# Experts' gather and spread as pairs of rounded matmuls; 24 modulation pieces moved from the experts into the second mixer

## The diff under test

- `htok` (tokens by rows) is kept as a rounded part and a remainder, and so is the experts' result `y`; `pick` and its turned form are made in the rounded type. A gather is 32 rounded matmuls with 128 moving columns in place of 16 plain fp32 ones; a spread is 16 rounded ones with 256 columns in place of 8 plain ones.
- The gathered tokens (`hx_hi`, `hx_low`) have one buffer in place of two, so the gather for the next expert moves from chunk 3 to behind the last w1/w3 unit. ScalarE now copies both halves of `y`, and VectorE takes the remainders after it.
- The 24 modulation pieces of layer 3 leave the experts: 18 stand inside the second mixer's VectorE work (6, 6, 3, 0, 3), 6 between the four banks of its output projection.
- The router's matmuls start with each channel block as it is ready; the exponential of the routing stands ahead of the first three weight roundings; the mixer's second part of the modulation sums (32 matmuls with one column) moves ahead of `mixer1(1)`.

```diff
-        hx_low = [rounded(f"hx_low{i}", [P, KB, P], "arena", 7168 + 2048 * i) for i in range(2)]
+        hx_hi = rounded("hx_hi", [P, KB, P], "arena", 6144)
+        hx_low = rounded("hx_low", [P, KB, P], "arena", 7168)
+        htok_hi = rounded("htok_hi", [P, TB, DM], "arena", 8192)
+        htok_low = rounded("htok_low", [P, TB, DM], "arena", 10240)
+        spread_t = [rounded(f"spread_t{i}", [P, T], "arena", 12288 + T * i)[:, :] for i in range(2)]
+        picks = [rounded(f"pick{i}", [P, TB, P], "arena", 12800 + T * i) for i in range(2)]
         ht_hi = [rounded(f"ht_hi{i}", [P, MOE_WIDE], "gate_w", 1024 * i) for i in range(2)]
         ht_low = [rounded(f"ht_low{i}", [P, MOE_WIDE], "gate_w", 1024 * i + 512) for i in range(2)]
-        y_tok = nc.alloc_sbuf_tensor_at("y_tok", [P, DM], F32, offset=at["gate_rows"])
+        y_hi = rounded("y_hi", [P, DM], "gate_rows")
...
-                need("h_ready", KB)
                 fill(0)
-                for tb in range(TB):
-                    for kb in range(KB):
+                for kb in range(KB):
+                    need("h_ready")
+                    for tb in range(TB):
                         mm(bank[0][:, tb * 8:tb * 8 + 8], h[:, kb, tb * P:(tb + 1) * P], router[:, kb, :],
-                           start=(kb == 0), stop=(kb == KB - 1),
+                           start=(kb == 0 and tb == 0), stop=(kb == KB - 1), shared=True,
                            inc="routing_psum" if tb and kb == KB - 1 else None)
                 assert not owed
...
-
                 def gather(e):
 
                     pe.wait_ge(s["moe_gather_in"], 2 * e + 1)
-                    if e >= 2:
-                        pe.wait_ge(s["moe_added"], 4 * (e - 1))
+                    if e:
+                        pe.wait_ge(s["moe_spread_t"], e)
+                    else:
+                        need("htok_sb", 1)
                     for kb in range(KB):
+                        out = bank[6 + kb // 4][:, (kb % 4) * P:(kb % 4 + 1) * P]
                         for tb in range(TB):
...
-                        pe.wait_ge(s["moe_gather_in"], 2 * (e + 1) + 2)
-                    else:
+                    pe.wait_ge(s["moe_gather_in"], 2 * e + 2)
+                    if e:
                         pe.wait_ge(s["moe_added"], 4 * e)
                     for tb in range(TB):
-                        nc.tensor.transpose(bank[6][:, tb * P:(tb + 1) * P], pick(e)[:, tb, :], ident)
+                        nc.tensor.transpose(bank[6][:, tb * P:(tb + 1) * P], picks[e % 2][:, tb, :].bitcast(F32),
+                                            ident)
                     for tb in range(TB):
-                        mm(bank[6][:, 2 * P:2 * P + 1], pick(e)[:, tb, :], small[:, 64 + 8 * tb + e:65 + 8 * tb + e],
...
 
                 def spread(e, pairs):
 
                     if 0 in pairs:
                         pe.wait_ge(s["moe_spread_t"], e + 1)
-                        pe.wait_ge(s["moe_y"], 2 * (e + 1))
+                        pe.wait_ge(s["moe_y_low"], e + 1)
                     for j in pairs:
                         if j >= 2:
                             pe.wait_ge(s["moe_added"], 4 * e + j - 1)
                         for k in (2 * j, 2 * j + 1):
-                            mm(bank[6 + j % 2][:, (k % 2) * T:(k % 2 + 1) * T], y_tok[:, k * P:(k + 1) * P],
-                               MS["spread_t"][:, (e % 2) * T:(e % 2 + 1) * T], inc="moe_spread" if k % 2 else None)
+                            out = bank[6 + j % 2][:, (k % 2) * T:(k % 2 + 1) * T]
+                            low = y_low[k // 4][:, (k % 4) * P:(k % 4 + 1) * P]
+                            mm(out, y_hi[:, k * P:(k + 1) * P], spread_t[e % 2], stop=False)
+                            mm(out, low, spread_t[e % 2], start=False, inc="moe_spread" if k % 2 else None)
 
...
@@ -1135,12 +1142,12 @@
                     pe.wait_ge(s["moe_hi"], n + 1)
                     for i in range(kbs):
                         kb = part * kbs + i
-                        mm(out[:, 0:width], hx_hi[e % 2][:, kb, :], hi[:, i, :], start=(kb == 0), stop=False)
-                        mm(out[:, 0:width], hx_low[e % 2][:, kb, :], hi[:, i, :], start=False, stop=False)
...
                                 spread(e - 1, (0, 1) if part == 0 else (2, 3))
-                            if c == 3 and w == "w3" and part == 1 and e + 1 < EXPERTS:
+                            if c == 3 and w == "w3" and part == 1:
+                                prepare(e)
+                            if c == MOE_CHUNKS - 1 and w == "w3" and e + 1 < EXPERTS:
                                 gather(e + 1)
-                            if c == 4 and w == "w3" and part == 1:
-                                prepare(e)
                 spread(EXPERTS - 1, range(4))
                 pe.wait_ge(s["moe_added"], 4 * EXPERTS)
...
             start_modulation()
             norm_sum()
+            fill(2)
+            modulation(2, *MOD_PARTS[1])
...
                     need("htok_psum")
-                    func(MS["htok"][:, b * 512:(b + 1) * 512], bank[2 + b][:, :], ACT.Copy)\
+                    func(htok_hi[:, b // 2, (b % 2) * 512:(b % 2 + 1) * 512], bank[2 + b][:, :], ACT.Copy)\
                         .then_inc(s["htok_sb"], 1)
+                need("logits_sb")
+                tell(func(small[:, 48:64], small[:, 48:64], ACT.Exp), "sp_exp")
                 for n in range(3):
                     moe_high(n)
-                need("logits_sb")
-                tell(func(small[:, 48:64], small[:, 48:64], ACT.Exp), "sp_exp")
                 need("route_ready")
...
                                 act.wait_ge(s["units_used"], MOE0 + n + 1)
-                                func(y_tok[:, 0:512], bank[4][:, :], ACT.Copy, scale=small[:, 140 + e:141 + e])\
-                                    .then_inc(s["moe_y"], 1)
+                                for half in range(2):
+                                    func(y_hi[:, half * 512:(half + 1) * 512], bank[4 + half][:, :], ACT.Copy,
+                                         scale=small[:, 140 + e:141 + e]).then_inc(s["moe_y"], 1)
                             continue
                         if w == "w3" and part == (c < MOE_CHUNKS - 1):
...
                             high_turned(q - 1)
-                        if c == 3 and w == "w3" and part == 1 and e + 1 < EXPERTS:
+                        if c == 3 and w == "w3" and part == 1:
+                            prepared(e)
+                        if c == MOE_CHUNKS - 1 and w == "w3" and e + 1 < EXPERTS:
                             gathered(e + 1)
-                        if c == 4 and w == "w3" and part == 1:
-                            prepared(e)
 
...
 
-            late_pieces = iter(range(KB, ADA_PER_LAYER))
-
-            def late(li, count):
-                if li == 0:
-                    for _ in range(count):
-                        ada_piece(next(late_pieces))
+            late_pieces = (iter(range(KB, ADA_PER_LAYER)), iter(range(2 * ADA_PER_LAYER, 3 * ADA_PER_LAYER)))
+
+            def late(li, *counts):
+                for _ in range(counts[li]):
+                    ada_piece(next(late_pieces[li]))
...
                 col = lambda name, i: v[:, PACK1[name] + i:PACK1[name] + i + 1]
                 nc.vector.memset(M1["sc"], 0.0)
-                late(li, 3)
+                late(li, 3, 6)
...
                     dve.sem_inc(bank_free[g], 1)
                 dve.sem_inc(s["u_ready"], 1)
-                late(li, 3)
+                late(li, 3, 6)
...
                 tell(stt(view("kend"), bb, -1.0, bb[:, :, GLA_CHUNK - 1:].to_broadcast([P, 8, GLA_CHUNK]),
                          ALU.mult, ALU.add), "b_ready")
-                late(li, 3)
+                late(li, 3, 3)
...
                 settle(stt(M1["mu"], M1["mu"], 2.0, M1["rec"], ALU.mult, ALU.mult))
                 tell(ts(M1["mu"], M1["mu"], 1e-30, ALU.max), "rgchain_v")
-                late(li, 4)
+                late(li, 4, 0)
...
                     tell(ins, None, b)
                 dve.sem_inc(s["states_sb"], 1)
-                late(li, 3)
+                late(li, 3, 3)
...
                                  M1["silug"][:, head * T:(head + 1) * T], ALU.mult)
                 tell(ins, "ycat_ready")
-                modulation(li, 1, 2)
                 if li == 0:
+                    modulation(0, 1, 2)
                     split_low("w", 0, 0)
-                residual((2, 3, 5, 4), 16, "wout_psum")
-
-            def residual(banks, gate_col, name):
+                residual((2, 3, 5, 4), 16, "wout_psum", (0, 0, 0) if li == 0 else (2, 2, 2))
+                if li == 1:
+                    ada_finish(2)
+
+            def residual(banks, gate_col, name, pieces=(0, 0, 0)):
 
                 for j, b in enumerate(banks):
                     if name:
@@ -2013,6 +2024,8 @@
                     settle(ins)
                     dve.sem_inc(bank_free[b], 1)
```

(81 more changed lines are left out.)

1 line of the change is left out of this document (removed).

## The program it belongs to

```python
def first_block(x, c, ...):
    c_act = jax.nn.silu(c)
    for layer in range(DEPTH):                       # DEPTH = 2
        mod = c_act @ ada_w[layer] + ada_b[layer]    # 1024 x 6144
        sh_m, sc_m, gt_m, sh_f, sc_f, gt_f = [m[:, None, :] for m in jnp.split(mod, 6, axis=-1)]
        h = modulate(rms_norm(x, norm_mix_g[layer]), sh_m, sc_m)
        x = x + gt_m * hybrid_mixer(h, w_in[layer], ...)
        h = modulate(rms_norm(x, norm_ffn_g[layer]), sh_f, sc_f)
        f = swiglu(h, ...) if layer % 2 == 0 else moe_swiglu(h, router_w, moe_w1, moe_w3, moe_w2)
        x = x + gt_f * f

def moe_swiglu(h, router_w, w1, w3, w2):             # N_EXPERTS 8, TOP_K 2, D_FF 2816
    logits = (h @ router_w).astype(jnp.float32)
    top_v, top_i = lax.top_k(logits, TOP_K)
    probs = jax.nn.softmax(top_v, axis=-1)
    gates = jnp.sum(jax.nn.one_hot(top_i, N_EXPERTS, dtype=jnp.float32) * probs[..., None], axis=-2)
    y = jnp.zeros_like(h)
    for e in range(N_EXPERTS):
        y = y + gates[..., e:e + 1] * ((jax.nn.silu(h @ w1[e]) * (h @ w3[e])) @ w2[e])
    return y
```

## Where the time went without the edit

| | before |
|---|---|
| median of 3 runs | 2513.52 us (2510.71 to 2514.4) |
| profiled execution | 2506.21 us, its span 2504.4 us |
| TensorE matmul busy | 2348.2 us (94%) |
| VectorE busy | 1617.1 us (65%) |
| ScalarE busy | 1116.2 us (45%) |
| chain that ended last, TensorE's share | 84% |
| granted TensorE clock, mean | 0.961 |
| moved from HBM | 575.26 MB, 230 GB/s over the span |

### One profiled run, no edit

How to read it: one execution, slowest core, us unless ns; L and a number is a source line. 1 busy time by engine, 2 the same in 40 slices (tenths; PEclk the granted TensorE clock), 3 DMA queues, 4 the chain that set the end, 5 groups by cost and what they waited for, 6 DMA issues and landing times.

```text
span 2504.4 us, 31168 instructions
## 1 busy us (share of the span) xinstructions
PE 2348.2 (94%) x12979; PEld 2032.9 (81%) x12979; DVE 1617.1 (65%) x1720; ACT 1116.2 (45%) x1225; POOL 54.2 (2%) x101
## 2 busy tenths in 40 slices
PE   1989999997999999999999899999899899999997
PEld 1778999786888888888888778778899777788997
DVE  3674777254888989988989733144888531254675
ACT  0233443323766666776767522112544232124553
POOL 1100000000000000000000000000000000000000
PEclk9978999987999999999999989999999999899998
DMA  8762988322999999999999934224688453233551
GB/s 275 279 221 68 352 297 292 118 84 84 357 374 371 377 367 359 378 370 377 362 364 377 335 80 141 85 77 142 219 290 284 123 147 100 69 101 114 189 176 61
DMA packets 338883, 578.38 MB, mean 231 GB/s; under 512 B 48083, under 2 KB 208811, under 8 KB 326451
## 3 DMA queue, kind: packets, MB, share of 16 engines
q1 hardware_dynamic: 324738, 474.65, 55.3%
q0 software_dynamic: 13824, 100.67, 10.3%
q10 hardware_dynamic: 176, 1.02, 0.1%
HBM read 575.26 MB, written 1.05 MB: 230 GB/s over the span
## 4 chain that ended last, share of the span: by engine, by line
PE 84%; DVE 8%; ACT 4%; SPq 2%; issue 1%; DMA 1%; DVEq 0%; ACTq 0%
PE bank L516 82%; DVE w_low L1765 2%; ACT arena L1333 2%; SPq L406 2%; DVE ada_acc L1773 2%; DVE arena L1773 1%; PE bank L1120 1%; ACT w_hi L1333 1%; DMA ring<-in_moe_w 1%; DVE arena L1841 1%; ACT L1333 1%; DVE arena L2153 1%; DVE arena L1765 0%; ACT h L1333 0%; DVE arena L1991 0%
## 5 line engine op out<-in xcount | busy, mean ns | idle before, releaser
L1765 DVE TENSOR_TENSOR w_low<-ring,moe_w_hi 128x2048 fp32r<-128x2048 f32 x264 | 594.8, 2285 | 14.1 <-ACT moe_w_hi L1333 13.9
L1333 ACT ACTIVATE moe_w_hi<-ring 128x2048 fp32r<-128x2048 f32 x264 | 506.2, 1918 | 196.8 <-DMA ring<-in_moe_w 144.0
L516 PE MATMUL bank<-h,ring 128*128 128x256 f32 (+2 forms) x2208 | 515.8, 395 | 25.2 <-ACT h L1333 14.1
L516 PEld LDWEIGHTS bank<-h,ring 128*128 128x128 f32 (+2 forms) x2208 | 425.1, 194 | 104.3 <-issue 19.3
L516 PE MATMUL bank<-moe_w_hi,hx_hi 128*128 128x512 f32 (+1 forms) x768 | 286.8, 380 | 2.0 <-DVE hx_low L1765 2.0
L516 PE MATMUL bank<-h_hi,w_hi 128*128 128x256 f32 x1056 | 267.9, 291 | 18.0 <-ACT h L1333 12.3
L516 PE MATMUL bank<-moe_w_hi,hx_low 128*128 128x512 f32 (+1 forms) x768 | 283.2, 375 | 0.0
L516 PE MATMUL bank<-h_hi,w_low 128*128 128x256 f32 x1056 | 263.2, 285 | 0.0
L1333 ACT ACTIVATE arena<-bank 128x512 f32<-128x512 f32 (+2 forms) x186 | 96.8, 521 | 344.8 <-PE bank L516 312.2
L516 PEld LDWEIGHTS bank<-h_hi,w_hi 128*128 128x128 f32 x1056 | 202.3, 192 | 27.1 <-issue 12.7
L516 PEld LDWEIGHTS bank<-h_hi,w_low 128*128 128x128 f32 x1056 | 204.4, 194 | 0.0
(11 more groups left out here) (167 smaller groups left out, 3304.6 us busy)
## 6 DMA issues: line engine op xcount, KB each, us to landing
ring<-in_moe_w SPq DMA_DIRECT2D x264, 1024.0 KB, 7.2
ada_in<-in_ada_w POOLq DMA_DIRECT2D x96, 1024.0 KB, 7.4
ring<-in_w_in SPq DMA_DIRECT2D x56, 1024.0 KB, 5.4
ring<-in_ffn_w_up SPq DMA_DIRECT2D x44, 1024.0 KB, 6.3
ring<-in_ffn_w SPq DMA_DIRECT2D x33, 1024.0 KB, 6.3
ring<-in_ffn_w_down SPq DMA_DIRECT2D x22, 1024.0 KB, 5.1
ring<-in_w_out SPq DMA_DIRECT2D x16, 1024.0 KB, 5.1
ring<-in_w_br_mla SPq DMA_DIRECT2D x4, 1024.0 KB, 5.1
```

The lines of the kernel that those rows point to most:

```text
L516: ins = nc.tensor.matmul(out, lhsT, rhs, start=start, stop=stop, skip_group_check=shared)
L1333: return nc.scalar.activation(out, in_, f, **kw)
L1765: return nc.vector.tensor_tensor(out, a, b, op)
```

## Forecast, written ahead of the run

The prediction took TensorE, almost without a gap at full clock, to bound the experts. Its terms, -24 - 11 - 4 + 8 + 2 = -29, gave 2485 us; it predicted 2487 us, range 2466 to 2520.

## Measured

Change in run time: -0.35%.

The changed kernel takes 2501.1 us (median of 16 runs) against 2509.3 us for the kernel before on the same chips: ratio 0.9965, 95% interval 0.9951 to 0.9979, so about 8.8 us are gained. One of the 16 runs, 3833.9 us at a granted clock of 0.57, counts in the median and not in the ratio.

A forecast was written before the change was run, and what follows sets the result against it.

The forecast's parts named there:

- 35 us forecast in the experts: In the experts: -24 us from rounded gathers and spreads over eight experts, and -11 us from the ring's transfer waits.
- The gather: In each expert: 32 rounded matmuls with 128 columns take 2.05 us in place of 3.58, 1.5 us less.
- the line drawn through the costs at 256 and 512 columns: For the gather's matmuls: no measured row at 128 columns, so the line gave an estimate of 0.064 us each.
- The way to the other side: Rounded 128-column matmuls take 0.22 us, a gather 7.2 us; about 2525 us; slower by over 0.2% had chance 0.16.
- The spread: In each expert: 16 rounded matmuls of 0.12 us take 1.9 us in place of 3.44, 1.5 us less.
- The two ring waits: On the experts' chain, 8.61 and 9.17 us: most should go with 24 of 288 MB moved out, -11 us.
- The mixer: Second mixer: 24 VectorE passes (56 us) enter; later pieces arrive at the transfers' pace, gate path some 8 us late, +8 us.
- The router: Between the second mixer and the experts: the earlier exponential and the interleaved router bring -4 us.
- The single buffer and the longer way of y: In the experts: one hx buffer, and y going through ScalarE then VectorE, cost +2 us.

The follow-up runs named there:

- run 11: Not a run's label: the words "run 11 us" say that the 32 one-column matmuls, placed ahead of the mixer, take 11 us.

## Looking back

### Why the prediction was right in its direction and wrong in its size

The change was forecast to save 26 us (2487 us); it saves 8.8 (2501.1 us, ratio 0.9965, interval 0.9951 to 0.9979). **The main cause of so small a gain: the move of the modulation pieces earned about 9 us in the experts, and it cost about 10 us in the second mixer, together with the 32 one-column matmuls that moved with it.** And of the 35 us forecast in the experts only these 9 and one more came, as a gather of rounded matmuls is no faster than the plain one (3.58 us both) and the waits for transfers were hardly idle time. With that move alone undone (the 24 pieces and the 32 one-column matmuls back at their old places) the kernel took 2501.3 us, the same time: its experts took 812.2 us in place of 803.3, and its mixer reached the output projection at 549.9 us in place of 560.4. Starts in the mixer are good to some 4 us: three kernels with it unchanged reached that point at 545.4, 546.8 and 549.9 us. What is left of the gain is mostly the router's 6 us.

- **The gather, forecast at -1.5 us an expert, saved nothing.** The first step that failed is the line drawn through the costs at 256 and 512 columns down to 128 (0.064 us). A gather of 32 rounded matmuls took 3.58 us, as the 16 plain ones did, 0.112 us each. By themselves, 192 columns cost 0.119 us, 256 cost 0.123, and a stationary tile of 64 columns with 128 moving ones 0.0625: so at 128 and 192 moving columns the time goes with the stationary tile's columns, and its load is the likely floor. The Trainium skill, page "TensorE: Matmul & The Clock Gate", section "LDWEIGHTS (loading the stationary operand)", says that a load's time goes with the stationary tile's columns, columns / 1.2 ns, which is 107 ns for 128. By that rule an estimate of the gather's floor is 32 x 0.107 = 3.4 us; the trace agrees, with 3.58 us. The way to the other side that the prediction named, 0.22 us a matmul and 2525 us in all, didn't happen either; its terms (+29, -12, -4 and +10) add up to +23, or 2536 us, unless the waits had still given 11.
- **The spread was sized right and paid almost only because of the move.** Forecast -1.5 us an expert, its matmuls shrank by 25.76 - 24.20 = 1.56 us. But before, TensorE and the transfers were both at their limit: 33 weight pieces and 3 modulation pieces, 37.7 MB, in 102.3 us are 369 GB/s, and no variant held more than 374 GB/s over a stretch of 100 us in the experts, but for one stretch of 382. With the pieces still in the experts the rounded spread took an expert only from 102.3 to 101.8 us (100.7 with the move), and all of them from 813.5 to 812.2 us. With their transfers cut to 64 KB each the same kernel needed 802.7 us, although VectorE made all of its passes. This is what the prediction left out: it took TensorE's saving in full because TensorE stood on the chain.
- **The two ring waits, 8.61 and 9.17 us on the chain, forecast to give 11 us, were hardly idle time.** The second step that failed is reading a link of the chain as time that the bottleneck waited. In the stretches with the two waits TensorE of the kernel before was busy for 19.33 and 19.43 of 20 us:

```profile
640.00:660.00 20.00, 19.33 (x89) 15.40 (x87) 16.55 (x13) 12.83 (x9) 0.53 (x1) 1.00 1.01 382
...
1400.00:1420.00 20.00, 19.43 (x110) 16.54 (x109) 17.85 (x11) 13.55 (x11) 0.53 (x1) 1.00 1.00 351
```

  The chain went through the transfer while TensorE still had 48 matmuls to do, 11 us of work. By TensorE's idle time the two are worth 1.2 us together. By the chain either is worth 0.9 us: the kernel before needs 18.08 us, from 642.10 to 660.18 us, for the work that takes the changed kernel 17.19 (652.29 to 669.48), and the stretch around the second wait, from 1359.19 to 1412.26 us, is 0.89 us longer too.
- **The experts' 10.2 us add up from this:** 11.0 us for seven spreads (the eighth stands behind the last weight matmul), 1.8 for the two waits, less 2.6 for the first piece of 72 weight matmuls. That piece took 19.62 us in place of 17.00, at a granted clock of 0.50 from 600 to 620 us and 0.77 from 620 to 640, against 0.69 and 1.00 before.
- **The mixer, forecast at +8 us, lost 10.5 us.** The mechanism named (passes that wait for their transfers ahead of the gate path) was right and about right in size: with only one early matmul left, the pieces alone made the output projection 7.1 us late. The third step that failed is a term put at nothing: the 32 one-column matmuls that go ahead of the mixer. Late in the mixer they had stood where TensorE would have waited anyway. Ahead of it they fill 3.5 us of waiting and run 11 us, partly at a granted clock of 0.5; with them early and the pieces back in the experts, the kernel took 2513.1 us, 12 us more than with the whole move undone. The two losses overlap. Against the kernel before the profile shows 13.6 us; the 3 us beyond 10.5 also stand in the kernel with the move undone, whose clock from 440 to 450 us was 0.77 against 0.91.
- **The router, forecast at -4 us, gave 6 us**: 69.1 us from the output projection to the first expert matmul became 63.1, and 62.7 to 63.0 in the kernels of every experiment that can be compared. The chains show three parts, none of which was run by itself: three roundings of weights (5.39 us) no longer stand ahead of the exponential, the router's matmuls start 3.4 us behind the output projection in place of 6.3, and the remainders of `htok` add 2.4 us.
- **The single buffer and the longer way of y, forecast at +2 us, cost nothing that shows**: from the experts' last weight matmul to layer 3's first 29.4 us, before 30.5.

The sum as measured, by stretches of the profiles with the clock's 3 us taken out: +10.5 mixer, -6.0 router, -10.2 experts, -1.1 behind them, together -6.8 us against -8.8 (-5.3 to -12.3) by the medians. What is left over, 2 us, lies within that interval, and its place isn't known.

### What to carry to other kernels

Before a saving on the busiest engine is counted, put the bytes of the stretch over its time: where the queues are as full as the engine, only the smaller of the two savings counts, and a link of the chain that names a transfer is worth only the time in which the engine was idle, which the busy times of that stretch tell. Instructions that fill a wait are free only there: moved to make room for something, they cost their time at the new place, and the hole that they leave gives nothing back. Splitting a plain fp32 matmul in two rounded ones paid with 256 moving columns and not with 128, at a stationary tile of 128 columns.

### What the runs showed of the hardware that was not expected

- A rounded matmul with a stationary tile of 128 columns didn't go below about 0.11 us: 0.119 us at 192 moving columns, 0.112 at 128 in the kernel, 0.111 at 64; with 64 stationary and 128 moving columns 0.0625 us.
- The granted clock can fall while TensorE is busy throughout. In the kernel that runs matmuls only, it was 1.00 in the groups of 512 columns and 0.50 from 75 to 95 us: in the end of the group of 64 columns, in all of that of 128 and in the start of that of 192. It was 1.00 again from 95 us, still in the group of 192:

```profile
65.00:70.00 5.00, 5.00 (x29) 4.32 (x28) 0.00 (x0) 0.00 (x0) 1.00 0.00 0
70.00:75.00 5.00, 5.00 (x45) 5.00 (x44) 0.00 (x0) 0.00 (x0) 0.95 0.00 0
75.00:80.00 5.00, 5.00 (x25) 5.00 (x25) 0.00 (x0) 0.00 (x0) 0.50 0.00 0
...
90.00:95.00 5.00, 5.00 (x25) 5.00 (x25) 0.00 (x0) 0.00 (x0) 0.50 0.00 0
95.00:100.00 5.00, 5.00 (x47) 5.00 (x46) 0.00 (x0) 0.00 (x0) 1.00 0.00 0
```

- With the pieces in the experts HBM gave this core 369 to 374 GB/s over nearly all stretches of 100 us there (once 361 and once 382), with the 16 DMA engines at a share of 1.00, and up to 408 GB/s over 10 us in the second mixer. The Trainium skill, page "DMA: Bandwidth & Descriptors", section "Where 436 GB/s comes from", puts the limit from HBM at about 358 GB/s for a core, half of what two cores share. Here one core was at work, and the measured rate is higher; the measurement decides.
